# A two-layer decoder with gathered experts: VectorE's own order kept by pipeline drains, and slots and diagonals counted in larger steps

**Profiler page.** One profiled execution on the slowest core, in us unless ns is written; L12 is line 12 of the kernel. 1 busy time (PEld: TensorE's weight loads), 2 busy tenths in 40 slices (PEclk: granted clock), 3 DMA queues, 4 the chain that ended last, 5 costly groups with the idle time before them and its releaser, 6 DMA issues.

```text
span 1934.1 us, 14465 instructions
## 1 busy us (share of the span) xinstructions
PE 1531.5 (79%) x4023; PEld 714.0 (37%) x4023; DVE 1106.5 (57%) x2713; ACT 360.6 (19%) x916; POOL 1056.8 (55%) x1111
## 2 busy tenths in 40 slices
PE   8999986767887775689988774888986849777677
PEld 3467635335432221334433522333333413222223
DVE  2333235667574555766786556675874657665541
ACT  1032212111231111131221111221211211111111
POOL 1100014666666666667666466766665557666663
PEclk9965597978999988899989997998998979998999
DMA  5210216999999988899999898999998789998896
GB/s 177 76 58 0 87 46 230 405 376 353 346 351 383 359 341 342 309 379 418 417 418 417 347 378 310 401 418 417 418 417 342 279 342 370 382 365 323 347 376 234
DMA packets 184126, 616.74 MB, mean 319 GB/s; under 512 B 19275, under 2 KB 20811, under 8 KB 184054
## 3 DMA queue, kind: packets, MB, share of 16 engines
q0 software_dynamic: 152064, 553.72, 72.9%
q1 hardware_dynamic: 31990, 62.17, 8.6%
HBM read 614.77 MB, written 1.05 MB: 318 GB/s over the span
## 4 chain that ended last, share of the span: by engine, by line
issue 35%; PE 27%; DVE 13%; POOL 10%; DMA 9%; another core or an unknown queue 5%; ACT 0%; SPq 0%; DVEq 0%; POOLq 0%
POOL arena L603 10%; PE bank L681 9%; PE bank L882 8%; DMA arena<-peer_u,idx 5%; DVE arena L1592 4%; DMA arena<-peer_v,idx 3%; PE bank L783 3%; PE bank L755 1%; PE bank L744 1%; PE bank L856 1%; DMA wring<-gla_w_in 1%; PE bank L831 1%; DVE h L1601 1%; DVE best_j L1540 1%
## 5 line engine op out<-in xcount | busy, mean ns | idle before, releaser
L882 PE MATMUL bank<-arena 128*128 128x512 f32 x1944 | 971.9, 640 | 319.9 <-DMA arena<-peer_v,idx 149.2
L1592 DVE CUSTOM_DVE_ANT_0 arena<-arena,bank 128x1024 f32<-128x1024 f32 x528 | 628.0, 1218 | 328.9 <-DMA arena<-peer_u,idx 244.1
L603 POOL DMA_INDIRECT arena<-peer_u,idx x528 | 513.1, 972 | 372.4 <-issue 146.2
L882 PEld LDWEIGHTS bank<-arena 128*128 128x128 f32 x1944 | 368.7, 200 | 882.3 <-issue 476.3
L603 POOL DMA_INDIRECT arena<-peer_v,idx x528 | 513.7, 973 | 248.0 <-issue 143.2
L681 PE MATMUL bank<-wring,hT 128*128 128x512 f32 (+5 forms) x604 | 262.7, 588 | 13.8 <-issue 9.0
L1187 ACT ACTIVATE arena<-con,wgt 128x128 f32<-128x128 f32 x486 | 156.1, 390 | 441.8 <-issue 213.7
L681 PEld LDWEIGHTS bank<-wring,hT 128*128 128x128 f32 (+1 forms) x604 | 108.5, 182 | 161.1 <-issue 151.0
L568 POOL TENSOR_TENSOR small<-small,con 128x1 f32<-128x1 f32 (+2 forms) x12 | 8.5, 709 | 134.5 <-DVEq L1358 85.0
L1176 ACT ACTIVATE gl<-dots 128x16 f32<-128x16 f32 x33 | 7.1, 216 | 397.8 <-issue 252.5
L581 POOL COPY arena<-gws 128x288 f32 x16 | 8.9, 554 | 117.5 <-PE bank L744 100.7
(11 more groups left out here) (155 smaller groups left out, 976.9 us busy)
## 6 DMA issues: line engine op xcount, KB each, us to landing
wring<-gla_w_in SPq DMA_DIRECT2D x12, 2048.0 KB
arena<-peer_u,idx POOLq DMA_INDIRECT x528
arena<-peer_v,idx POOLq DMA_INDIRECT x528
wring<-gla_w_out SPq DMA_DIRECT2D x4, 2048.0 KB
wring<-peer_w_query SPq DMA_DIRECT2D x4, 2048.0 KB
wring<-attn_w_in SPq DMA_DIRECT2D x2, 2048.0 KB
wring<-attn_w_out SPq DMA_DIRECT2D x2, 2048.0 KB
gws<-peer_w_query SPq DMA_DIRECT2D x2, 2048.0 KB, 10.4
```

Source lines behind the costliest of these rows:

```text
L603: nc.gpsimd.indirect_dma_start(out=ring[:, slot, :], out_offset=None, in_=table.rearrange("l e d -> (l e) d"), in_offset=bass.IndirectOffs ...
L882: last = nc.tensor.matmul(yacc[:, 512 * i:512 * i + 512], wdiag[:, k, :], vrow[:, v_slot(g, k), 512 * i:512 * i + 512], start=first, stop= ...
L1592: v.tensor_tensor_reduce(out=rows, in0=rows, in1=xnow, scale=1.0, scalar=0.0, op0=ALU.mult, op1=ALU.add, accum_out=dots[:, g % 2, k:k + 1] ...
```

**Old kernel.**

| | before |
|---|---|
| median of 3 runs | 1934.46 us |
| the profiled execution, time / span | 1935.96 us / 1934.1 us |
| PE busy | 1531.5 us (79%) |
| VectorE busy | 1106.5 us (57%) |
| GpSimd busy | 1056.8 us (55%) |
| ScalarE busy | 360.6 us (19%) |
| mean DMA rate over the span | 319 GB/s |
| 528 gathers of `peer_u`, 528 of `peer_v` | 972 and 973 ns of GpSimd each |
| 528 products on VectorE | 1218 ns each |

**Reference program.**

```python
def peer_ffn(h, w_query, sub_keys, expert_u, expert_v):
    ...
    def block(xb):
        q = (xb @ w_query).reshape(tb, PEER_HEADS, 2, PEER_KEY_DIM // 2)
        s = jnp.einsum('thpd,pnd->thpn', q, sub_keys).astype(jnp.float32)
        top_s, top_i = lax.top_k(s, k)
        cand_s = top_s[:, :, 0, :, None] + top_s[:, :, 1, None, :]
        cand_i = top_i[:, :, 0, :, None] * PEER_N_KEYS + top_i[:, :, 1, None, :]
        best_s, best_j = lax.top_k(cand_s.reshape(tb, PEER_HEADS, k * k), k)
        idx = jnp.take_along_axis(cand_i.reshape(tb, PEER_HEADS, k * k), best_j, axis=-1)
        gate = jax.nn.softmax(best_s, axis=-1)
        u = expert_u[idx]
        act = jax.nn.gelu(jnp.einsum('thkd,td->thk', u, xb).astype(jnp.float32))
        w = (gate * act).astype(xb.dtype)
        return jnp.einsum('thk,thkd->td', w, expert_v[idx])
```

**Patch.**

`Steps` and its semaphore are gone: each wait for VectorE's own count, and each wait of VectorE for another semaphore that it had itself raised, becomes `dve.drain()`. Products raise `u_used` after every second one, mixes raise `v_mixed` once for two picks, and the diagonals raise `diag_ready` once for half a tile (8 picks); the waits of the other engines are recomputed for this.

```diff
-        MIXED, ADDED = [0], [0]
+        PAIRS = TOPK // 2
+        ADDED = [0]
         for g in range(TILES):
-            MIXED.append(MIXED[-1] + len(by_tensor(g)))
...
-                eng.wait_ge(v_mixed, MIXED[g] + by_tensor(g).index(k) + 1)
+                eng.wait_ge(v_mixed, PAIRS * g + k // 2 + 1)
...
-                    at_least(pool, u_used, n - U_RING + 1)
+                    at_least(pool, u_used, (n - U_RING) // 2 + 1)
...
-                    pe.wait_ge(diag_ready, MIXED[g] + mine.index(k) + 1)
+                    pe.wait_ge(diag_ready, 2 * g + k // PAIRS + 1)
...
-                    last.then_inc(v_mixed, 1)
+                    if k % 2 or k + 1 not in mine:
+                        last.then_inc(v_mixed, 1)
...
-                act.wait_ge(u_used, TOPK * g)
+                act.wait_ge(u_used, PAIRS * g)
...
-                for k in by_tensor(g):
-                    if k // (TOPK // 2) != half:
-                        continue
+                for k in [k for k in by_tensor(g) if k // PAIRS == half]:
...
-                    nc.scalar.activation(wdiag[:, k, :], ident if g else const("place"), ACT.Copy,
-                                         scale=wgt[:, g % 2, k:k + 1]).then_inc(diag_ready, 1)
+                    last = nc.scalar.activation(wdiag[:, k, :], ident if g else const("place"), ACT.Copy,
+                                                scale=wgt[:, g % 2, k:k + 1])
+                last.then_inc(diag_ready, 1)
...
-                steps.chain(v.max(values[:, 0:8], vals))
-                steps.did(v.match_replace(rest_ap, values[:, 0:8], vals, -3e38))
-                steps.did(v.max_index(indices[:, 0:8], values[:, 0:8], vals))
-                steps.settle()
-                steps.chain(v.max(values[:, 8:16], rest_ap))
-                steps.chain(v.max_index(indices[:, 8:16], values[:, 8:16], rest_ap))
+                v.max(values[:, 0:8], vals)
+                dve.drain()
+                v.match_replace(rest_ap, values[:, 0:8], vals, -3e38)
+                v.max_index(indices[:, 0:8], values[:, 0:8], vals)
+                dve.drain()
+                v.max(values[:, 8:16], rest_ap)
+                dve.drain()
+                v.max_index(indices[:, 8:16], values[:, 8:16], rest_ap)
+                dve.drain()
...
-                v.tensor_tensor_reduce(out=rows, in0=rows, in1=xnow, scale=1.0, scalar=0.0,
-                                       op0=ALU.mult, op1=ALU.add, accum_out=dots[:, g % 2, k:k + 1]).then_inc(u_used, 1)
+                last = v.tensor_tensor_reduce(out=rows, in0=rows, in1=xnow, scale=1.0, scalar=0.0,
+                                              op0=ALU.mult, op1=ALU.add, accum_out=dots[:, g % 2, k:k + 1])
+                if k % 2:
+                    last.then_inc(u_used, 1)
...
                 wait_landed(dve, 1, g, k)
-                at_least(dve, v_added, ADDED[g] + by_vector(g).index(k))
+                dve.drain()
...
-                steps.did(v.reciprocal(zs[:, 2:3], zs[:, 1:2]))
-                dve.wait_ge(u_used, TOPK * (g + 1))
+                v.reciprocal(zs[:, 2:3], zs[:, 1:2])
+                dve.drain()
                 dve.sem_inc(dots_ready, 1)
```

More of the change, by code:

```diff
@@ L102, in constants @@
     return c
[L105 to L120, removed]
 def gain_units(n):
@@ L1329, in _ @@
             v = nc.vector
-            steps = Steps(dve, d_step)
             n_norm = [0]
@@ L1337, in squares @@
             def squares(src, junk, out):
-                steps.did(v.tensor_tensor_reduce(out=junk, in0=src, in1=src, scale=1.0, scalar=0.0, op0=ALU.mult,
-                                                 op1=ALU.add, accum_out=out))
+                v.tensor_tensor_reduce(out=junk, in0=src, in1=src, scale=1.0, scalar=0.0, op0=ALU.mult,
+                                       op1=ALU.add, accum_out=out)
             def mean(ap, width):
-                steps.did(v.tensor_scalar(ap, ap, 1.0 / width, EPS, ALU.mult, ALU.add))
+                v.tensor_scalar(ap, ap, 1.0 / width, EPS, ALU.mult, ALU.add)
             def roots():
                 n_norm[0] += 1
-                steps.settle()
+                dve.drain()
                 dve.sem_inc(norm_ms, 1)
@@ L1374, in _ @@
             dve.sem_inc(o_taken, 1)
-            steps.did(v.memset(g1T[0:32, :, :], 1.0))
-            steps.did(v.memset(h[0:PAD, 0, :], 0.0))
+            v.memset(g1T[0:32, :, :], 1.0)
+            v.memset(h[0:PAD, 0, :], 0.0)
             v.memset(skT[:, :, :], 0.0).then_inc(sk_zero, 1)
             dve.wait_ge(x_in, 32)
-            steps.settle()
+            dve.drain()
             norm(0, range(NB))
@@ L1387, in _ @@
                 for to, a in ((k_all, 0), (v_all, P)):
-                    steps.did(v.tensor_copy(to[0:n, b, 0:HALF, 0:HD].rearrange("p (g r) d -> p g r d", g=2),
-                                            src[0:n, a:a + P].rearrange("p (g d) -> p g d", g=2).unsqueeze(2)
-                                            .broadcast_to([n, 2, 4, HD])))
+                    v.tensor_copy(to[0:n, b, 0:HALF, 0:HD].rearrange("p (g r) d -> p g r d", g=2),
+                                  src[0:n, a:a + P].rearrange("p (g d) -> p g d", g=2).unsqueeze(2)
+                                  .broadcast_to([n, 2, 4, HD]))
                 is_emptied(v.tensor_copy(low[0:n, b, 0:256], src[0:n, 256:512]), u)
@@ L1396, in _ @@
             dve.wait_ge(small_in, SMALL_LOADS * 16)
-            steps.did(v.memset(sink[:, HALF:HEADS], NEG))
+            v.memset(sink[:, HALF:HEADS], NEG)
             for b in range(NB):
-                wait_emptied(dve, ("mid", b))
-                wait_emptied(dve, ("low", b))
+                dve.drain()
                 squares(low[:, b, 0:Q_LORA], rt[:, 0:Q_LORA], small[:, 6 + b:7 + b])
-                steps.settle()
+                dve.drain()
                 squares(low[:, b, Q_LORA:Q_LORA + KV_LORA], rt[:, 0:KV_LORA], small[:, 9 + b:10 + b])
-                steps.settle()
+                dve.drain()
             mean(small[:, 6:9], Q_LORA)
@@ L1410, in _ @@
                     ap = low[:, b, a:a + w]
-                    steps.did(v.scalar_tensor_tensor(out=ap, in0=ap, scalar=small[:, s + b:s + b + 1], in1=low_gain[:, a:a + w],
-                                                     op0=ALU.mult, op1=ALU.mult))
-            steps.settle()
+                    v.scalar_tensor_tensor(out=ap, in0=ap, scalar=small[:, s + b:s + b + 1], in1=low_gain[:, a:a + w],
+                                           op0=ALU.mult, op1=ALU.mult)
+            dve.drain()
             dve.sem_inc(low_ready, 1)
@@ L1420, in rotate @@
                 for i, (x, y) in enumerate(((x1, cos), (x2, sin), (x2, cos), (x1, sin))):
[L1421 to L1425, removed]
+                    v.tensor_tensor(t[i], x, y, ALU.mult)
+                dve.drain()
+                v.tensor_tensor(dst1, wide(t[0]), wide(t[1]), ALU.subtract)
+                v.tensor_tensor(dst2, wide(t[2]), wide(t[3]), ALU.add)
+                dve.drain()
             n = NB * ROPE
@@ L1435, in _ @@
                                            ALU.mult), u)
-            for b in range(NB):
-                wait_emptied(dve, ("qa", b))
+            dve.drain()
             dve.sem_inc(heads_ready, 1)
-            steps.did(v.memset(hT[:, :, 0:PAD], 0.0))
+            v.memset(hT[:, :, 0:PAD], 0.0)
             for b in range(NB):
@@ L1446, in _ @@
                                                unit_ap(u, 0, 384)[0:n], QD ** -0.5, None, ALU.mult), u)
-            for b in range(NB):
-                for i in range(2):
-                    wait_emptied(dve, ("uq", b, i))
+            dve.drain()
             def take_kT(hh, par):
@@ L1511, in _ @@
                     src = unit_ap(u)[0:n].rearrange("p (h d) -> p h d", h=4)
-                    steps.did(v.tensor_copy(k_mla[0:n, b, 4 * i:4 * i + 4, 0:HD], src[:, :, 0:HD]))
+                    v.tensor_copy(k_mla[0:n, b, 4 * i:4 * i + 4, 0:HD], src[:, :, 0:HD])
                     is_emptied(v.tensor_copy(v_all[0:n, b, HALF + 4 * i:HALF + 4 * i + 4, :], src[:, :, HD:2 * HD]), u)
-            for b in range(NB):
-                for i in range(2):
-                    wait_emptied(dve, ("ukv", b, i))
+            dve.drain()
             dve.sem_inc(heads_ready, 1)
@@ L1528, in mixed_attention @@
                     add_to_h(("ao", b, i), b, i)
-                for i in range(2):
-                    wait_emptied(dve, ("ao", b, i))
+                dve.drain()
                 norm_sums([b])
             def best16(vals, rest_ap, values, indices):
-                steps.chain(v.max(values[:, 0:8], vals))
-                steps.did(v.match_replace(rest_ap, values[:, 0:8], vals, -3e38))
-                steps.did(v.max_index(indices[:, 0:8], values[:, 0:8], vals))
-                steps.settle()
-                steps.chain(v.max(values[:, 8:16], rest_ap))
-                steps.chain(v.max_index(indices[:, 8:16], values[:, 8:16], rest_ap))
```

(98 more changed lines are left out.)

3 lines of the change are left out of this document (removed).

**Forecast.** From about 300 us on, the kernel was taken as bound by GpSimd's serial gathers, waiting for ring slots that VectorE's products free. 1934 - 60 (stalls removed) + 10 (pairing) = about 1884 us, range 1825 to 1950 us.

**After the run.** Change in run time: +2.6%.

The kernel after took 1984.69 us (median of 9 runs, 1968.84 to 1988.64) against 1934.57 us (10 runs); the ratio is 1.0259, 95% interval 1.0229 to 1.0289. It is 2.6% slower, some 50 us; 1884 us, in a range of 1825 to 1950 us, had been forecast. Every ratio in this document compares fast executions of two kernels from one session, and in the sessions of the experiments the kernel before had medians of 1947.03 and 1944.59 us, so that a ratio is not the quotient of the time beside it and 1934.57 us.

What follows compares the result with a forecast made beforehand.

Steps and rivals of the forecast that it cites:

- The stall belongs to the counted step, a drain does not have it: VectorE's choice of experts: its 103.5 us of idle was put down to counted steps arriving late; drains should remove most.
- the forecast gain of 60 us: VectorE's choice of experts: somewhat over half of 103.5 us idle saved, as the ring hides part of each stall.
- Undisturbed steps cost what they did: VectorE's steps without a stall: the number of fences stays about the same, so no cost was added.
- The pairing costs 10 us, 33 us at most: First ring's slots, freed up to one product (1.22 us) later: 33 us at most, 10 us taken.
- 54 waits: GpSimd's waits for VectorE's products, 142.9 us in all; half were taken as hit by one product's delay.
- The strongest way to the other side: Stall is the pipeline's or instruction supply's, drains stand as long, held-back slots cost 20 to 30 us: 1958 us; slower 0.22.

**Why the prediction was wrong.**

**The main cause.** The kernel became 2.6% slower because the slots of the first ring are given back in pairs, and, as a second part, because the drains cost something instead of gaining. Product 4 is the last one before the choice of experts, and its slot is now counted only with product 5, behind the choice. GpSimd, which issues the gathers, therefore runs out of slots earlier: in one tile 6.0 us after the choice began in place of 9.5 us. Its idle time in front of the gather that needs that slot went to 182.0 us, where 96.4 us had stood in front of the next one. This pairing alone, put into the kernel before, gave a ratio of 1.0188 (1.0108 to 1.0269); taken out of the kernel after, it left 1.0052 (1.0000 to 1.0103) of 1.0259. One single count more per tile, for product 4, emptied the 182.0 us, though 133.4 us then stood in front of the next product's gather, and brought 1.0126 (1.0054 to 1.0198), half of the loss. The rest, down to the 1.0052 of single counts for all products, lies in the other pairs or in the spread of the measurement; that was not separated. The drains alone gave 1.0136 (1.0056 to 1.0216), and without them, with everything paired, the kernel stood at 1.0091 (1.0050 to 1.0131). So taking out the pairing gave back 2.1% and taking out the drains 1.7%, with intervals that overlap: that both cost is shown, that the pairing costs more is likely. Only for the pairing is it shown how.

**"The stall belongs to the counted step, a drain does not have it": wrong, and the step on which the forecast gain of 60 us stood.** With drains in place of all counted steps, and everything else counted as before, VectorE still stood up to 5.9 us at the same steps of the choice, and the kernel took 1976.07 us, ratio 1.0136 (1.0056 to 1.0216), slower and not faster. The argument was that the stalls stand only in front of operations that follow a wait. That is true, but it holds for any wait for completion. By the trace, what is late is that the operation before counts as done, whichever way this is asked. In the tile read for each kernel VectorE's late steps start about multiples of 0.70 us apart, and the semaphore updates that the trace holds, those of the DMA landings too, come one by one in that step. A drain that followed a 0.42 us operation ended 5.9 us behind it, together with one of these updates. The rows could tell a stall at waits from one in the supply of instructions, but not one kind of wait from the other; I took the first for the second.

**"Undisturbed steps cost what they did": slightly wrong.** A step starts 0.03 us behind the end of the one before it with a count and 0.08 us behind it with a drain. An undisturbed choice of experts took 5.7 us before and 6.0 us after. Where a wait of before had long been satisfied the drain costs more: the 42 operations in which VectorE adds a row of `peer_v` itself started 0.08 us before the end of the product in front of them in the kernel before, 0.09 us after it in the kernel after. The Trainium skill, VectorE: DVE Perf Modes, section The DRAIN you can't avoid, says of copies in a chain that "the semaphore costs nothing extra here"; by that, there was nothing to win in undisturbed steps. The trace does not bear this out for these operations: a step that waits for nothing starts 0.08 us before the end of the one in front, a counted one 0.03 us after it, so a count costs about 0.11 us and a drain 0.04 to 0.05 us more. The explicit drains are also instructions of their own: there are 680 of them, where only 293 of the waits that they replace had been instructions (14852 instructions in all in place of 14465).

**"The pairing costs 10 us, 33 us at most": the mechanism was named, the size was wrong.** Alone it cost 1.9%, 36 us of 1935, above even the bound of 33 us. Priced was one product (1.22 us) at half of 54 waits, and "much of it" was let vanish with the stalls, which did not vanish. What happens is another thing: the lost slot gives tiles that had just got by a pause of their own. From the kernel before to the kernel after GpSimd's pauses over 6 us around the choice of experts went from 9 to 15 (78.1 to 138.9 us), most of them 8 to 11 us long, and those of 3 to 6 us from 3 to 11. Such a loss comes in steps of a pause more than in steps of a product.

**Why the pauses are that long and so much alike.** In one tile of each kernel the late steps ended about 4.5 us after GpSimd's last gather (728.95 us and 733.5 us, 732.17 us and 736.66 us); over all choices that took over 12 us the median is 4.5 us before and 4.2 us after. This is about the time in which the DMA engines finish what they have been given: in the first tile they still moved 398 GB/s from 729.0 to 733.4 us and 9 GB/s from 733.6 us on, in the second 391 GB/s from 732.2 to 736.5 us and 7 GB/s from 737 us on. In both VectorE's late steps went on until then, and GpSimd resumes only when VectorE has ended the choice and the next product. A freed slot thus lengthens the stall of a tile that stalls anyway: with product 4 counted singly, the pause there was still 9.54 us. That full DMA engines hold VectorE's completions up fits the rows but was not tried, and it cannot be all: some choices ran undisturbed while they were full. Nor was it tried whether the recording of the trace itself delays completions; the trace does not hold all updates in these stretches.

**The strongest way to the other side** was forecast as 1958 us, by a drain that stands as long as a count and by slots held back. Both parts of it hold, and it came out 27 us short because it had no cost for the drains and, at 20 to 30 us, too small a one for the slots. The parts were: drains 1.4%, products in pairs 1.9 to 2.1%, together more than the 2.6% measured. The pairs of mixes and halves of diagonals seem to give back 0.8 to 1.0%: 1.0188 against 1.0091 without drains, 1.0136 against 1.0052 with them. Both pairs of intervals overlap, so this is likely and not shown.

**What stays open:** which of the drains cost the 1.4% (with those of the choice alone the ratio was 1.0057, 1.0004 to 1.0111), by what way they cost it, and what it is that holds completions up while gathers run back to back.

**What to carry to other kernels.**

Before counts of a ring are made coarser, look at where the partner of each count stands: the count should fall on the last use before a long block, never on the first one behind it. A stall in front of waits shows only that completion came late; whether another kind of wait escapes it has to be tried alone, before it is priced. Where a ring just covers a block, a lost slot can cost a whole pause in each tile that falls over the edge, and the price is to be taken from the tiles that pause, not from the delay of one count.

**What the runs showed of the hardware.**

Completions can reach VectorE several microseconds late while GpSimd issues gathers back to back: a drain ended 5.9 us after the operation in front of it (726.55 to 732.45 us), and a counted step came 5.95 us late in the kernel before. In such stretches recorded semaphore updates come at a pace of 0.70 us; over the kernel before these stretches add to 256 us, over the kernel after to 259 us (counting runs of seven or more updates that are 0.5 to 0.95 us apart). Removing the counted steps did not shorten them. The records are not complete there (377 landings for 169 gathers that raise their semaphores by 16 each). The stalls over 1.5 us fell where the DMA engines were 86% busy or more, and in the tile read for each kernel the last late step started about when these had nothing left to move (at 733.54 us before, where 398 GB/s fell to 9 GB/s between 733.4 and 733.6 us; at 736.66 us after, where 391 GB/s fell to 7 GB/s between 736.5 and 737 us).

Between VectorE operations of one kernel, a step that waits for nothing started 0.08 us before the end of the record in front, one behind a counted wait 0.03 us after it, one behind a drain 0.07 to 0.08 us after it.
